# Last gated layer: the eight squared tiles of the late norm are added on VectorE and summed with one matmul

## The diff under test

`sum_squares` adds the eight squared tiles in three steps of two tiles at a time and a last one of tile on tile. VectorE now runs it in the last gated layer, between the second half of w_lo of the first pair and the first split of the next pair. TensorE runs `late_sum`, one ones-matmul on the added tile, in place of the eight of `norm_sum`, and does so before the last tile of the second unit instead of ahead of the rest of the second unit. The wait for the second half of w_lo moves from the first unit's loop into the second unit's. In the two other interleaved pairs only that wait moves.

```diff
             post_and_pre(7, 4)
             second_half_lo("glu2_up")
+            sum_squares(5, SEQ)
             split_lo(GEMMS["glu2_up"]["first"] // 2 + 1, 0, UNIT)
             dve.wait_ge(norm_rstd, 9)
             glu2()
...
                             tile_products(kt, 0)
                             if kt == 0:
                                 pe.wait_ge(half_lo, outer[0])
+                            if kt < OUTER_KT:
+                                tile_products(kt, 1)
+                        for kt in range(OUTER_KT, KD):
                             if kt == KD // 2:
                                 pe.wait_ge(lo_ready, pair * 2 + 4)
-                            if kt < OUTER_KT:
-                                tile_products(kt, 1)
-                        if outer[1]:
-                            outer[1]()
-                        for kt in range(OUTER_KT, KD):
+                            if kt == KD - 1 and outer[1]:
+                                outer[1]()
                             tile_products(kt, 1)
...
-            def late_sum(n, T):
-                pe.wait_ge(sq_summed, n + 1)
+            def late_sum(at, T):
+                pe.wait_ge(sq_summed, at + 1)
                 T_.matmul(ps[:, 4, 0:T], ones, sq[:, 0, 0:T], start=True, stop=True).then_inc(norm_ss, 1)
...
-            gemm("glu2_up", from_tiles(6, 3), ..., outer=(4, lambda: norm_sum(5, SEQ)))
+            gemm("glu2_up", from_tiles(6, 3), ..., outer=(4, lambda: late_sum(4, SEQ)))
```

More of the change, by code:

```diff
@@ L2697, in _ @@
             pe.wait_ge(shift_set, 1)
-            gemm("glu2_up", from_tiles(6, 3), xh, xl, SEQ + 2, ada="glu2_up", sums=(1, 5), outer=(4, lambda: norm_sum(5, SEQ)))
+            gemm("glu2_up", from_tiles(6, 3), xh, xl, SEQ + 2, ada="glu2_up", sums=(1, 5), outer=(4, lambda: late_sum(4, SEQ)))
             down = GEMMS["glu2_down"]["first"]
```

## What the kernel has to compute

```python
def rms_norm_2(x, g):
    x32 = x.astype(jnp.float32)
    y = x32 * lax.rsqrt(jnp.mean(x32 * x32, axis=-1, keepdims=True) + EPS)
    return (y * g.astype(jnp.float32)).astype(x.dtype)

def swiglu(u, w_gate, w_up, w_down):
    return (jax.nn.silu(u @ w_gate) * (u @ w_up)) @ w_down

def sublayer(h, i, fn, resid_w):
    ...
    u = rms_norm_2(h, norm_pre[l, i]) * (1.0 + scale) + shift
    return h + resid_w * gate * rms_norm_2(fn(u), norm_post[l, i])
...
h = sublayer(h, 2, lambda u: swiglu(u, ffn2_w_gate[l], ffn2_w_up[l], ffn2_w_down[l]), 0.5)
```

## Where the time went without the edit

| what | value |
|---|---|
| time, median of 3 runs | 1435.36 us (1434.87 to 1436.18) |
| profiled execution: its own time, its span | 1439.83 us, 1438.0 us |
| TensorE matmuls busy | 1365.4 us, 95% of the span |
| VectorE busy | 981.4 us, 68% |
| ScalarE busy | 619.9 us, 43% |
| chain that ended last | PE 79%, DVE 9%, ACT 6%, issue 4%, DMA 1% |

### Profiler output for the unedited kernel

How to read it: one execution, slowest core, us unless ns; L and a number is a source line. 1 busy time by engine, 2 the same in 40 slices (tenths; PEclk the granted TensorE clock), 3 DMA queues, 4 the chain that set the end, 5 groups by cost and what they waited for, 6 DMA issues and landing times.

```text
span 1438.0 us, 28582 instructions
## 1 busy us (share of the span) xinstructions
PE 1365.4 (95%) x11418; PEld 1309.9 (91%) x11418; DVE 981.4 (68%) x1336; ACT 619.9 (43%) x669; POOL 76.4 (5%) x107
## 2 busy tenths in 40 slices
PE   7999999999999898999998999997999988899998
PEld 5998899999999897999998999997998878899986
DVE  5765578887677764788866777776784346796644
ACT  5265444344344243544433444434334454544443
POOL 3000000000101000000000011100120000000000
PEclk9999999999999999999999999999999999999999
DMA  6641165557855322655676678984673233475553
GB/s 201 205 147 59 59 199 162 180 190 192 240 171 188 119 91 90 203 175 183 200 213 194 205 263 265 286 235 146 215 248 118 89 118 131 144 252 176 175 173 120
DMA packets 243786, 252.34 MB, mean 175 GB/s; under 512 B 4793, under 2 KB 228284, under 8 KB 243716
## 3 DMA queue, kind: packets, MB, share of 16 engines
q1 hardware_dynamic: 232448, 211.96, 47.2%
q0 software_dynamic: 11072, 39.33, 8.1%
q10 hardware_dynamic: 196, 0.06, 0.0%
HBM read 250.28 MB, written 1.05 MB: 175 GB/s over the span
## 4 chain that ended last, share of the span: by engine, by line
PE 79%; DVE 9%; ACT 6%; issue 4%; DMA 1%; DVEq 0%; ACTq 0%; SPq 0%
PE ps L2086 62%; PE ps L2706 4%; ACT w_hi L443 3%; DVE w_lo L1043 3%; PE ps L2110 2%; DMA raw<-in_ffn_w_down 1%; PE ps L2297 1%; PE ps L2308 1%; DVE proj L1063 1%; PE ps L2610 1%; PE ps L2164 1%; PE ps L2054 1%; PE ps L2232 1%; PE ps L2259 0%; PE ps L2568 0%
## 5 line engine op out<-in xcount | busy, mean ns | idle before, releaser
L2086 PE MATMUL ps<-x_hi,w_hi 128*128 128x272 f32 (+2 forms) x2080 | 602.3, 290 | 12.0 <-DVE x_lo L1211 4.2
L2086 PE MATMUL ps<-x_hi,w_lo 128*128 128x272 f32 (+2 forms) x2080 | 594.6, 286 | 0.0
L2086 PE MATMUL ps<-x_lo,w_hi 128*128 128x272 f32 (+2 forms) x2080 | 594.6, 286 | 0.0
L1043 DVE TENSOR_TENSOR w_lo<-raw,w_hi 128x2048 fp32r<-128x2048 f32 (+1 forms) x187 | 449.6, 2404 | 200.7 <-ACT w_hi L443 199.9
L443 ACT ACTIVATE w_hi<-raw 128x2048 fp32r<-128x2048 f32 (+1 forms) x187 | 373.1, 1996 | 422.8 <-PE ps L2086 371.6
L2086 PEld LDWEIGHTS ps<-x_hi,w_hi 128*128 128x128 f32 x2080 | 395.8, 190 | 15.9 <-issue 13.4
L2086 PEld LDWEIGHTS ps<-x_lo,w_hi 128*128 128x128 f32 x2080 | 395.9, 190 | 0.3
L2086 PEld LDWEIGHTS ps<-x_hi,w_lo 128*128 128x128 f32 x2080 | 396.0, 190 | 0.0
L2086 PE MATMUL ps<-g_hi,w_hi 128*128 128x256 f32 (+2 forms) x592 | 169.8, 287 | 9.3 <-DVE g_lo L1929 3.0
L2086 PE MATMUL ps<-g_hi,w_lo 128*128 128x256 f32 (+2 forms) x592 | 168.5, 285 | 0.0
L2086 PE MATMUL ps<-g_lo,w_hi 128*128 128x256 f32 (+2 forms) x592 | 168.1, 284 | 0.0
(11 more groups left out here) (369 smaller groups left out, 1459.4 us busy)
## 6 DMA issues: line engine op xcount, KB each, us to landing
raw<-in_ffn_w_gate SPq DMA_DIRECT2D x44, 1024.0 KB, 5.2
raw<-in_ffn_w_up SPq DMA_DIRECT2D x44, 1024.0 KB, 5.2
v_tok<-in_w_ada POOLq DMA_DIRECT2D x72, 512.0 KB, 4.5
raw<-in_ffn_w_down SPq DMA_DIRECT2D x24, 1408.0 KB, 7.1
raw<-in_w_in SPq DMA_DIRECT2D x20, 1024.0 KB, 5.2
raw<-in_fox_w_in SPq DMA_DIRECT2D x16, 1024.0 KB, 5.7
raw<-in_hgrn_w_in SPq DMA_DIRECT2D x16, 1024.0 KB, 5.4
raw<-in_ffn_w_down SPq DMA_DIRECT2D x11, 1024.0 KB, 4.9
```

The lines of the kernel that those rows point to most:

```text
L1043: V.tensor_tensor(w_lo[s][:, 0:size], raw[s][:, 0:size], w_hi[s][:, 0:size].bitcast(F32), ALU.subtract).then_inc(lo_ready, 1)
L2086: ins = T_.matmul(dst, w[:, kt, m * P:(m + 1) * P], x[:, kt, 0:T], start=(kt == 0 and i == 0), stop=(kt == kts - 1 and i == 2))
```

## Expected

The prediction took TensorE to bound the kernel. Its terms, 3.0 + 0.8 - 0.2 - 0.8, were given as 2.8 to 3.0 us less: 1432.4 us from 1435.36, range 1431.2 to 1434.0.

## Timing with the edit

The edit hardly moved the run time (-0.38%).

The changed kernel took 1432.15 us (median of 9 runs, 1430.07 to 1436.82), the kernel before 1439.70 us (median of 9, 1434.87 to 1442.50). The ratio is 0.9962, with a 95% interval of 0.9945 to 0.9980: about 5.5 us less (2.9 to 7.9). This ratio on record is not the quotient of the two medians, which lie 7.55 us apart; the argument goes by the ratio. The first three of the nine runs before are those of the time before above (1434.87 to 1436.18); the six others took 1438.70 to 1442.50, so the median of 1439.70 is not that of the start. A second comparison on another occasion, 12 runs against 29, gave 0.9975 (0.9960 to 0.9991): 3.6 us less (1.3 to 5.7).

The account below looks back on a forecast made before the run.

Parts of the forecast that it names:

- The ones-matmuls, 3.0 us less: First pair of the last gated layer: eight ones-matmuls, 3.45 us on TensorE, become about 0.43 us, 3.0 us less.
- The adds on VectorE fit its idle time: Adds of about 2.6 us fit VectorE's idle 4.55 us before the split of 1244.83, ending near 1242.9.
- The moved wait, about 0.8 us less: The wait for w_lo's second half moves behind the rest of the first unit, where it is long over: 0.8 us less.
- Where the gain was to be given back: TensorE waits for w_lo 0.2 us before the second pair and gives back 0.8 us at its second unit.
- as forecast (1.1): VectorE's first evacuation moves only from 1247.24 to about 1246.1, after the single ones-matmul before the last tile.
- The lead stays to the end: After the second unit's w_lo, VectorE needs slightly less per pair than TensorE, so the remaining gain lasts to the end.
- the way to slower that the prediction named: VectorE's later splits 1 us late in each of four modulation pairs: 4 us lost against 3, 1436.4 us; slower had 0.04.

## Looking back

### Why the prediction fell short

The prediction was 1432.4 us from 1435.36, 3.0 us less, in a range of 1431.2 to 1434.0. Its terms add up to 2.8 us, not 3.0; the number given is the upper end. Taken from the same start, the measured ratio of 0.9962 is 1429.9 us, 5.5 us less, outside the range. The direction was right. That the nine runs of the changed kernel have their median at 1432.15 us, close to 1432.4, is chance: beside them the kernel before took 1439.70 us and not 1435.36. The second comparison, 0.9975, would be 1431.8 us, inside the range.

**The main cause of the measured gain** is two things taken off TensorE's path in the first pair of the last gated layer: eight ones-matmuls became one (3.45 us became 0.45), and TensorE no longer waits inside the pair for the second half of w_lo. The second has no fixed price. In every trace without extra matmuls TensorE enters the pair with its clock at half (1.2 GHz). In some executions the clock is back at full about 3 us after the first matmul (an early rise), in others after 6 us (a late rise). The table has the time from that first matmul to the start of the third pair (the stretch), each from one trace:

| change | late rise | early rise |
|---|---|---|
| kernel before | 30.80 us | 32.27 us |
| wait alone moved | 29.82 us | no trace |
| sum alone changed | no trace | 30.63 us |
| both, the changed kernel | 28.10 us | 27.23 us |

So the moved wait is worth 0.98 us with a late rise (30.80 to 29.82) and 3.40 us with an early one (30.63 to 27.23). The changed sum is worth 1.7 us in either case (29.82 to 28.10, 32.27 to 30.63); its 3.0 us are not all kept. Together they save 2.7 or 5.0 us. Behind this stretch both kernels need the same 176.3 us. Both of the measured differences, 5.5 us (2.9 to 7.9) and 3.6 us (1.3 to 5.7), are compatible with a mix of the two cases; how often each occurs was not counted. Of seven traces taken of this kernel and its variants without added matmuls, four had the early rise; of the kernel before and of the changed kernel, it was one of two traces each.

**The ones-matmuls, 3.0 us less: right.** They measured 3.45 minus 0.45 us.

**The adds on VectorE fit its idle time: right.** They took 2.6 us and ended 1.03 us before the next split could start with a late rise, and 0.18 us before it with an early one. So they fit, barely in the second case.

**The moved wait, about 0.8 us less: this is the step that failed.** The prediction took its price from the one trace read beforehand, with 0.67 us of idle time, as if it were fixed. It measured 0.98 us in the case of that trace and 3.40 us in the other. That trace had TensorE at 1.2 GHz for the first 6 us of the pair, so it came late to the wait. The end of the wait is set by VectorE, 9.42 us after the first matmul in both traces of the kernel before. In the second, the clock rose after 3 us, TensorE idled 2.12 us at the same point, the clock fell again, and the 18 matmuls behind the wait took 3.94 us instead of 2.45. An early rise cost the kernel before 1.47 us (30.80 to 32.27) and saved the changed kernel 0.87 us (28.10 to 27.23), together the 2.34 us by which the gains differ (5.04 against 2.70). With twelve extra matmuls ahead of the pair, which kept the clock at full into it, the same appeared: 32.27 us for the kernel before, 27.23 us for the changed one.

The Trainium skill, "TensorE: Matmul & The Clock Gate", section "HAM oscillation — how this bites in real kernels", describes such a loop: a wait between bursts of matmuls, the clock throttled, the next tile cold; there the wait is for a DMA and lasts 3 to 5 us. In the trace with the early rise a shorter wait, 2.12 us for VectorE, was followed by 0.50 as granted clock.

**Where the gain was to be given back: wrong place, nearly the right size.** The prediction gave back 0.2 us before the second pair and 0.8 us before its second unit, each time to w_lo. In the traces of the changed kernel w_lo is in time. TensorE waits 1.08 us, once, before the second pair, for PSUM banks that VectorE has still to evacuate, and the 96 matmuls behind that stop took 0.27 us longer than before (11.77 against 11.50). The evacuation began 15.18 us after the first matmul instead of 16.32, so 1.14 us earlier, as forecast (1.1). What the prediction left out is that TensorE has to wait for the end of it too, 0.8 us more (1242.83 to 1243.60 in the trace of the changed kernel). The evacuation stands behind a split (the subtraction that makes w_lo for the next pair) in VectorE's order, and the split waits for ScalarE, which waits for the end of the first unit. With the single ones-matmul two tiles earlier, the inverse root (rstd) was ready 0.66 us ahead of the evacuation, and the stretch took 27.18 us against 27.23, both with an early rise: the sum is not what holds it.

**The lead stays to the end: right.** From the start of the third pair to the end the kernel before took 176.28 us, the changed one 176.25 us. So the way to slower that the prediction named, later splits in the pairs with modulation, did not occur.

**Not in the prediction:** the wait was also moved in two earlier interleaved pairs. TensorE did not wait inside them for w_lo in either kernel. With the wait alone moved the kernel took 0.9981 of the time before (0.9968 to 0.9995), 2.7 us less; with the sum alone changed 0.9988 (0.9975 to 1.0002), 1.7 us less, which is not clear of zero. Both sizes agree with the table, 0.98 to 3.40 us and 1.7 us, but the intervals are too wide to prove it.

What stays open: how much of the 5.5 us is the change and how much is chance, since even the larger price of the stretch is 5.0 us and the second comparison gave 3.6 us. One unchanged kernel reached the last pair at 1230.92 us in one trace and 1225.44 in another. TensorE's longest waits before it are alike in the two to within 0.5 us, while the granted clock differs (0.91 against 0.97 from 540 to 600 us, 0.94 against 0.97 from 780 to 840 us), so the clock is the likely reason; this was not tested. Small gains need many runs here.

### What to carry to other kernels

Idle time behind a semaphore is not a price but a race between two engines: ask what set the arrival of each, and what happens if the one that waits comes early. Where TensorE begins at the low clock, its arrival can differ between runs of one program (here by 1.45 us, idle times of 0.67 and 2.12 us), so read such a stretch in more than one trace before sizing a change of under 1%. When a matmul group is shortened, look next at who frees its PSUM banks and where that instruction stands in its engine's order.

### What the runs showed of the hardware

A faster start made the pair slower. With the clock up early, the kernel before needed 32.27 us for a stretch that takes 30.80 us with the clock up late. TensorE then idled 2.12 us (2.61 us with the extra matmuls), its granted clock fell to 0.50 just after it had resumed, and the 18 matmuls behind the wait took 3.94 us instead of 2.45. With the sum alone changed it idled 2.10 us there, and the clock fell to 0.50 as well. An idle time of 0.67 us in the same place had no such effect, nor had the 1.08 us ahead of the second pair in the changed kernel. Ahead of the pair TensorE idled 3.2 us, and its granted clock was 0.50 when it resumed, in all seven traces without extra matmuls; with them its idle time there was 0.47 us and the clock stayed at 1.00. The point of the rise differed between executions of one program: about 3 us or about 6 us after the first matmul of the pair.
